# Two-block transformer kernel: sixteen v blocks taken for one dense tile between the gate batches, and fetched again for the other tile at the end

**Profiler page.** One profiled execution on the slowest core, in us unless ns is written; L12 is line 12 of the kernel. 1 busy time (PEld: TensorE's weight loads), 2 busy tenths in 40 slices (PEclk: granted clock), 3 DMA queues, 4 the chain that ended last, 5 costly groups with the idle time before them and its releaser, 6 DMA issues.

```text
span 2863.0 us, 32244 instructions
## 1 busy us (share of the span) xinstructions
PE 2716.7 (95%) x12062; PEld 2057.0 (72%) x12062; DVE 1595.0 (56%) x3064; ACT 937.4 (33%) x1684; POOL 1362.7 (48%) x1004
## 2 busy tenths in 40 slices
PE   8989999998999899999998789999999999999996
PEld 7856888776888678888777678888888864444442
DVE  1033044476314343440224757999999999756667
ACT  3275343655424333222334433111113670000001
POOL 4432444566446234444352436645446664645445
PEclk9999999999999999999999899999999999999999
DMA  5321233332244136663331035999999849999998
GB/s 164 104 58 30 74 105 92 113 102 70 102 141 145 53 93 194 206 185 123 78 105 38 30 110 205 377 409 408 409 409 385 318 146 409 409 411 409 410 409 327
DMA packets 219373, 598.85 MB, mean 209 GB/s; under 512 B 22337, under 2 KB 47314, under 8 KB 218834
## 3 DMA queue, kind: packets, MB, share of 16 engines
q1 hardware_dynamic: 135280, 300.70, 30.7%
q0 software_dynamic: 75968, 275.81, 24.9%
q10 hardware_dynamic: 7970, 20.28, 2.2%
HBM read 584.84 MB, written 7.41 MB: 207 GB/s over the span
## 4 chain that ended last, share of the span: by engine, by line
PE 72%; DMA 11%; DVE 9%; POOL 3%; ACT 2%; issue 2%; POOLq 0%; DVEq 0%; ACTq 0%; SPq 0%
PE ps L1893 14%; PE ps L1373 14%; PE ps L1374 13%; PE ps L1375 13%; DMA rows<-in_v,expert 6%; DMA rows<-in_u,expert 5%; DVE ps L2597 2%; PE ps L1882 2%; DVE rows L2583 2%; PE ps L1339 1%; POOL wlo L1148 1%; PE ps L1912 1%; PE ps L1472 1%; POOL rows L1279 1%; PE ps L1559 1%
## 5 line engine op out<-in xcount | busy, mean ns | idle before, releaser
L1148 POOL TENSOR_TENSOR wlo<-wraw,whi 128x1024 fp32r<-128x1024 f32 x258 | 627.3, 2442 | 799.5 <-ACT whi L614 709.8
L614 ACT ACTIVATE whi<-wraw 128x1024 fp32r<-128x1024 f32 x258 | 270.0, 1058 | 693.0 <-PE ps L1375 593.4
L1928 PE MATMUL ps<-stream,hg 128*128 128x512 f32 x1024 | 441.7, 594 | 7.8 <-DMA stream<-in_v 7.0
L1893 PE MATMUL ps<-haff,stream 128*128 128x256 f32 x2048 | 445.6, 379 | 2.2 <-ACT stg L1038 2.2
L1373 PE MATMUL ps<-hhi,whi 128*128 128x512 f32 x1088 | 428.4, 394 | 15.6 <-DVE hlo L2059 8.7
L1893 PEld LDWEIGHTS ps<-haff,stream 128*128 128x128 f32 x2048 | 388.0, 190 | 53.8 <-ACT stg L1038 2.4
L1375 PE MATMUL ps<-hhi,wlo 128*128 128x512 f32 x1088 | 425.5, 391 | 0.0
L1374 PE MATMUL ps<-hlo,whi 128*128 128x512 f32 x1088 | 425.3, 391 | 0.0
L1279 POOL DMA_INDIRECT rows<-in_u,expert x256 | 275.6, 1077 | 239.8 <-DVE hid L2583 122.4
L1928 PEld LDWEIGHTS ps<-stream,hg 128*128 128x128 f32 x1024 | 195.2, 191 | 253.6 <-issue 244.8
L2583 DVE CUSTOM_DVE_ANT_0 rows<-rows,h_s 128x1024 f32<-128x1024 f32 x256 | 318.4, 1247 | 83.4 <-DMA rows<-in_u,expert 83.2
(11 more groups left out here) (485 smaller groups left out, 4331.8 us busy)
## 6 DMA issues: line engine op xcount, KB each, us to landing
stream<-in_ut SPq DMA_DIRECT2D x128, 512.0 KB, 6.8
stream<-in_v SPq DMA_DIRECT2D x128, 512.0 KB, 6.8
wraw<-in_w_in SPq DMA_DIRECT2D x96, 512.0 KB, 3.6
wraw<-in_w_ada SPq DMA_DIRECT2D x48, 512.0 KB, 4.1
wraw<-in_w_gu SPq DMA_DIRECT2D x88, 256.0 KB, 3.7
wraw<-in_w_down SPq DMA_DIRECT2D x22, 512.0 KB, 3.5
decs<-acs_kept ACTq DMA_DIRECT2D x16, 512.0 KB, 3.6
wraw<-in_w_br_ssm SPq DMA_DIRECT2D x16, 512.0 KB, 3.5
```

What stands on the lines that cost most here:

```text
L614: act.activation(whi[:, n % WSLOTS, 0:kn, :], wraw[:, n % WSLOTS, 0:kn, :], ACT.Copy).then_inc(w_hi, 1)
L1148: pool.tensor_tensor(wlo[:, n % WSLOTS, 0:kn, :], wraw[:, n % WSLOTS, 0:kn, :], whi[:, n % WSLOTS, 0:kn, :].bitcast(F32), ALU.subtract).th ...
L1893: ins = pe.matmul(ps[:, n % 2, 0:ND], stream[j][:, k, :], haff2[:, 1, k, :], start=k == 0, stop=k == KD - 1)
L1928: ins = pe.matmul(ps[:, 2 * i + half, :], hg[:, n, P * i:P * i + P], stream[j][:, 4 * half:4 * half + 4, :], start=n == 0, stop=n == NKEYS ...
```

**Timings so far.**

| | us |
|---|---|
| time, median of three runs (lowest, highest) | 2867.69 (2867.66, 2868.34) |
| the profiled execution, span | 2863.0 |
| TensorE matmul busy | 2716.7 (95%) |
| VectorE busy | 1595.0 (56%) |
| ScalarE busy | 937.4 (33%) |
| GpSimd busy | 1362.7 (48%) |
| matmuls of the v blocks (L1928), 1024 records, 8 a block | 441.7 |
| DMA bytes, mean rate | 598.85 MB, 209 GB/s |

**Computes.**

```python
def peer_ffn(h, wq, subkeys, u, v):
    ...
    expert = jnp.take_along_axis(cand_i, best_pos, axis=-1)
    gates = jax.nn.softmax(best_v, axis=-1).astype(h.dtype)
    ...
    def block(args):
        xb, eb, gb = args
        ub = jnp.take(u, eb, axis=0)
        hid = jax.nn.gelu(jnp.einsum('tkd,td->tk', ub, xb), approximate=False) * gb
        vb = jnp.take(v, eb, axis=0)
        return jnp.einsum('tk,tkd->td', hid, vb)
    return lax.map(block, (xs, es, gs)).reshape(B, S, D)
# then: x = x + gate2 * peer_ffn(...), and a last rms_norm
```

**Patch.** The last sixteen v blocks (112 to 127) are taken out of order. As soon as the gates of the first dense tile (batches 20 to 31) are mixed, TensorE multiplies one of these blocks with that tile alone, two matmuls, and then makes two gate batches of the other tile, sixteen times. Blocks 0 to 111 follow for both tiles, and at the end blocks 112 to 127 are fetched a second time and multiplied with the second dense tile alone. So 144 v blocks are fetched, and 128 of them behind the gate stretch.

Banks 0 and 1 hold sums from the start, so the gate batches of the stretch use banks 2, 6 and 7, and TensorE takes no gathered rows there: its sixteen rows of the stretch (PE_HOLE) and their diagonals are gone, and VectorE takes these rows, eight of them between the batches of the stretch (ROW_AFTER), eight behind it. TensorE's 19 rows at the end stay.

```diff
--- before.py
+++ after.py
@@ -80,19 +80,20 @@
 HOT_DVE, HOT_ACT, HOT_POOL = (0,), (1, 2), (3,)
 GELU_AT = {4: 0, 21: 1, 30: 2, 49: 3, 69: 4, 88: 5, 110: 6, 117: 7}
 HOLE = TOPK * MIX_AFTER[0] + MIX_AFTER[1] + 1
-PE_HOLE = [divmod(HOLE + r, TOPK) for r in range(TOPK)]
+HALF_GATES = P // 4
+LAG = 16
+V_ORDER = [(n, (0,)) for n in range(NKEYS - LAG, NKEYS)] + [(n, (0, 1)) for n in range(NKEYS - LAG)] + [(n, (1,)) for n in range(NKEYS - LAG, NKEYS)]
 PE_TAIL = [(b, k) for b in (29, 30, 31) for k in range(11 if b == 29 else 1, TOPK, 2)]
 PE_TAIL[-2:] = [(31, TOPK - 2), (31, TOPK - 1)]
-PE_ROWS = PE_HOLE + PE_TAIL
+PE_ROWS = PE_TAIL
 PE_BLOCKS = sorted({b for b, _ in PE_ROWS})
 DVE_ROWS = [(b, k) for b in range(len(BLOCKS)) for k in range(TOPK) if (b, k) not in PE_ROWS]
 FIRST_DVE = {b: min(k for c, k in DVE_ROWS if c == b) for b in range(len(BLOCKS))}
 DIAGS, POOL_HOTS = 4, 4
 ENDS = (0, 2, 3, 1)
 NA = 4 * AHEAD
-HOLE_HALF = {AHEAD + 3 + 5 * x // 4: x for x in range(2 * TOPK)}
-HOLE_DIAG = {AHEAD + 4 + 5 * (2 * r + 1) // 4: r + DIAGS for r in range(TOPK - DIAGS)}
-HOLE_NEXT = [AHEAD + 7 + 5 * (2 * r + 1) // 4 for r in range(14)]
+ROW_AFTER = list(range(HALF_GATES + 3, ND // 4, 4))
+HOLE_NEXT = [m + 4 for m in ROW_AFTER if m + 4 < ND // 4]
 
 
 C_IDENT, C_NEGGE, C_NEGONE, C_LE, C_GT, C_ONE = (P * i for i in range(6))
@@ -430,7 +431,7 @@
             return b if b < AHEAD else b - 1
 
         def gate_bank(b):
-            return ((2, 6, 7) if b < AHEAD else (2, 0, 1))[b % 3]
+            return (2, 6, 7)[b % 3]
 
         def b4(bank, n=4):
 
@@ -565,7 +566,7 @@
                 for src, dst, width in segments:
                     sp.dma_start(wraw[:, n % WSLOTS, 0:kn, dst:dst + width], src).then_inc(landed[n % WSLOTS], 16)
             sp.wait_ge(tr_ready, KD * 5)
-            for m in range(2 * NKEYS):
+            for m in range(NKEYS + len(V_ORDER)):
                 if m < STREAM:
                     sp.wait_ge(w_hi, plain_before[max(range(m, NCHUNK, WSLOTS)) + 1])
                 else:
@@ -577,9 +578,10 @@
                 if m < NKEYS:
                     tile = a["ut"][m]
                 else:
-                    tile = a["v"][P * (m - NKEYS):P * (m - NKEYS) + P, :]
+                    first = P * V_ORDER[m - NKEYS][0]
+                    tile = a["v"][first:first + P, :]
                 sp.dma_start(stream[m % STREAM][:].rearrange("p a b -> p (a b)"), tile).then_inc(landed[m % STREAM], 16)
-                if m == NKEYS + 64:
+                if m == NKEYS + LAG + 64:
                     sp.wait_ge(x_spilled, 48)
                     sp.dma_start(xf[:], x_kept).then_inc(x_landed[0], 16)
                     sp.dma_start(gate2f[:], gates_kept[1:2, :].broadcast_to((P, D))).then_inc(x_landed[0], 16)
@@ -1116,8 +1118,6 @@
                     hots(n - AHEAD_FROM + 2)
             for b in range(AHEAD, ND // 4):
                 hots(b)
-                if b == AHEAD:
-                    row_diags(PE_HOLE[:DIAGS])
             for h in range(len(GELU_AT), PEER_HEADS):
                 row_gelu(0, h)
             for h in range(PEER_HEADS):
@@ -1913,22 +1913,24 @@
 
             pe.wait_ge(s("hg_ready"), NKEYS)
             pe.wait_ge(s("late_mixed"), 1 + NKEYS - AHEAD_FROM)
-            for b in range(AHEAD, ND // 4):
+            for b in range(AHEAD, HALF_GATES):
                 gate_batch(b)
-                if b in HOLE_HALF:
-                    ins = row_half(HOLE_HALF[b] // 2, HOLE_HALF[b] % 2)
-                    if HOLE_HALF[b] % 2:
-                        ins.then_inc(s("pe_row_used"), 1)
-            pe.wait_ge(s("mixed"), ND // 4)
-            for n in range(NKEYS):
-                j, count = tile_count(NKEYS + n)
+            pe.wait_ge(s("mixed"), HALF_GATES)
+            for m, (n, tiles) in enumerate(V_ORDER):
+                j, count = tile_count(NKEYS + m)
                 pe.wait_ge(landed[j], count)
-                for i in range(2):
+                if m == LAG:
+                    pe.wait_ge(s("mixed"), ND // 4)
+                for i in tiles:
+                    of_tile = [k for k, (_, t) in enumerate(V_ORDER) if i in t]
                     for half in range(2):
                         ins = pe.matmul(ps[:, 2 * i + half, :], hg[:, n, P * i:P * i + P], stream[j][:, 4 * half:4 * half + 4, :],
-                                        start=n == 0, stop=n == NKEYS - 1)
+                                        start=m == of_tile[0], stop=m == of_tile[-1])
                 ins.then_inc(s("v_mm"), 1)
-            for r in range(len(PE_HOLE), len(PE_ROWS)):
+                if m < LAG:
+                    for b in range(HALF_GATES + 2 * m, HALF_GATES + 2 * m + 2):
+                        gate_batch(b)
+            for r in range(len(PE_ROWS)):
                 ins = row_half(r, 0)
                 if r == len(PE_ROWS) - 1:
                     ins.then_inc(s("pe_row_used"), 1)
@@ -2583,8 +2585,6 @@
                     v.tensor_tensor_reduce(rows[j][:], rows[j][:], h2_s[:, t, :], 1.0, 0.0, ALU.mult, ALU.add, hid[:, n:n + 1]).then_inc(row_used, 1)
                     return
                 if k == FIRST_DVE[b] and b in PE_BLOCKS:
-                    if b == PE_HOLE[0][0]:
-                        head_weights(t, h).then_inc(s("wrow_ready"), 1)
                     v.wait_ge(s("wrow_ready"), PE_BLOCKS.index(b) + 1)
                 elif k == 0:
                     link(head_weights(t, h))
@@ -2648,13 +2648,6 @@
                 if b + 1 == AHEAD:
                     gate_matrices()
 
-            def hole_diagonal(r):
-
-                b, k = PE_HOLE[r]
-                n = TOPK * BLOCKS[b][2] + k
-                v.wait_ge(s("pe_row_used"), r - DIAGS + 1)
-                v.tensor_scalar(diag[:, r % DIAGS, :], ident, wrow[:, n:n + 1], None, ALU.mult).then_inc(s("diag_ready"), 1)
-
             def own_sums(t):
 
                 v.wait_ge(row_used, 1 + max(n for n, (b, k) in enumerate(DVE_ROWS) if BLOCKS[b][:2] == ("v", t)))
@@ -2666,7 +2659,7 @@
                     v.wait_ge(x_landed[0], 64)
                     link(v.tensor_tensor(yout[:, 0, :], h2_s[:, 0, :], gate2f[:], ALU.mult))
                     return
-                v.wait_ge(s("v_mm"), NKEYS)
+                v.wait_ge(s("v_mm"), 1 + max(m for m, (_, tiles) in enumerate(V_ORDER) if t - 2 in tiles))
                 acc = ps[:, 2 * (t - 2):2 * (t - 2) + 2, :].rearrange("p a b -> p (a b)")
                 link(v.tensor_tensor(yout[:, t, :], acc, gate2f[:], ALU.mult))
 
@@ -2697,16 +2690,14 @@
 
             def gate_matrices():
 
-                later_weights(PE_HOLE[-1][0])
                 v.wait_ge(s("hg_ready"), NKEYS)
                 hots(AHEAD)
                 for m in range(AHEAD, ND // 4):
                     if m + 1 < ND // 4:
                         hots(m + 1)
                     mix(m)
-                    if m in HOLE_DIAG:
-                        hole_diagonal(HOLE_DIAG[m])
-                v.wait_ge(s("pe_row_used"), TOPK)
+                    if m in ROW_AFTER:
+                        next_row()
 
             between_rows = {**{divmod(AHEAD_ROW + 2 * b, TOPK): partial(batch_ahead, b) for b in range(AHEAD)}, divmod(AHEAD_ROW - 2, TOPK): first_ahead,
                             (26, 15): lambda: later_weights(29), (27, 15): lambda: later_weights(30),
@@ -2727,9 +2718,6 @@
             for h in range(2, PEER_HEADS):
                 top_keys(0, h, between=next_row)
             for b, (kind, t, h) in enumerate(BLOCKS):
-                if b == MIX_AFTER[0] + 1:
-                    next_row()
-                    next_row()
                 if b in TOP_AFTER:
                     q = TOP_AFTER[b]
                     top_keys(*TOP_ORDER[2 * q], between=next_row)
@@ -2743,7 +2731,6 @@
                         between_rows[done]()
                 if (kind, t, h) == ("v", 0, PEER_HEADS - 1):
                     link(v.tensor_copy(h2_s[:, 0, :], own_sums(0)))
-                    link(v.tensor_tensor(h2_s[:, 0, :], h2_s[:, 0, :], row_sums(1), ALU.add))
             link(add_tile(1, own_sums(1)))
             for half in range(2):
                 c = slice(512 * half, 512 * half + 512)
```

**Predicted.** The prediction took DMA bytes to bound the kernel behind the gate stretch and VectorE to pace the stretch; 4 us (stretch) + 10 (eight rows) + 3 (end) = +17 us, 2884 us, 8 in 10 within 2873 to 2896.

**Outcome.** Change in run time: +0.83%.

The changed kernel takes 2890.49 us (median; 2887.0 to 2894.28), the kernel before 2867.97 beside it: ratio 1.0083, 95% interval 1.007 to 1.0095. It is 0.8% slower, 22.5 us. The profiled execution took 2887.0 us, its span is 2885.0 against 2863.0.

What follows compares the result with a forecast made beforehand.

Steps and rivals of the forecast that it cites:

- Bytes bind behind the stretch: After the gate stretch, DMA bytes bound the kernel: each 512 KB v block or gathered row takes 1.28 us at 408 GB/s.
- The second fetch gives back what the first one took from the idle DMA: Idle DMA in the gate stretch fetches sixteen v blocks, but they are fetched again, so 128 block fetches still lie behind.
- TensorE's 27 us do not count: Behind the stretch, TensorE loses 16 half blocks of 1.7 us, 27 us, which does not limit.
- v finished some 20 us earlier: At the kernel's end, v is done some 20 us sooner, while about 60 rows are left instead of 33.
- The strongest way to the other side: The end hangs on TensorE finishing v, so the 27 us count: 2845 us; chance of any faster outcome 0.07.
- Eight rows behind the stretch cost 8 x 1.28 = 10 us: Eight gathered rows move behind the gate stretch, adding 10 us of full DMA.
- The stretch grows by 4 us: Gate stretch: VectorE's rows less diagonals +6 us, a handover perhaps 1 us, vanishing small waits 3 us back: +4 us.
- its rows less its diagonals: In the gate stretch, VectorE loses twelve diagonals of 0.329 us and gains eight rows of 1.29 us: +6 us.
- a handover: In the gate stretch, TensorE waits for the first half's gates, costing perhaps 1 us.
- small waits that would go: In the gate stretch, small waits disappear and give 3 us back.
- 32 matmuls of 0.86 us: TensorE's work in the gate stretch stays equal, 32 matmuls of 0.86 us.
- VectorE alone at the end costs 3 us: After v, the first thirty rows run on VectorE alone, starting 1.39 us apart instead of 1.28: +3 us.

**Why the forecast of a slower kernel was right, and where its parts were not.**

The main cause of the 22.5 us: behind the gate stretch this kernel is bound by DMA bytes, and the change moved eight more gathered rows of 512 KB there (10.0 us, which came back when these rows were taken in the stretch); the stretch itself grew by 10.5 us, as VectorE took eight rows of 1.28 us for TensorE there, and it and TensorE waited longer for each other. What it gained, 27 us of TensorE's time behind the stretch, was worth nothing.

**Bytes bind behind the stretch: right.** The forecast argued from 408 GB/s with DMA at 1.02. Without the second fetch of the sixteen v blocks (8.4 MB, 20 us at 409 GB/s), and with TensorE's work the same, the changed kernel fell from 2890.5 to 2871.3 us, 17 to 19 us allowing for the kernel before that was timed beside each. With the fetches kept and the sixteen blocks' matmuls cut to one short one each it stayed at 2889.0 us. The Trainium skill, "DMA: Bandwidth & Descriptors", section "Specifications", puts the ceiling of the 16 DMA engines at 435 GB/s and the limit of one core at HBM at about 358. The trace shows 409 for hundreds of microseconds, under the first and above the second, and the measurement decides. The Trainium skill, "Perfetto Trace Analysis", section "Roofline", states that a single active core can pull more than 358 GB/s and is bounded by its 16 DMA engines. By that rule the trace agrees: their busy share is 1.03 there.

**The second fetch gives back what the first one took from the idle DMA: right.** The forecast put 128 block fetches behind the stretch in both kernels; the traces have 124 in both, as four are fetched ahead of it, and the same holds. With the early v blocks undone and only the rows moved, the time behind the stretch was 525.9 us, with them 525.2. Had the early blocks spared it bytes, it would have fallen with them.

**TensorE's 27 us do not count: right.** In the changed kernel the last v matmul starts at 2794.3 us, 434.5 behind the stretch's end; in the kernel before at 2797.6, 448.3 behind it. The forecast had v finished some 20 us earlier; it was 3.3, or 14 counted from the stretch's end, because TensorE, with half the work per block at the end, waited for the stream. The group of v matmuls behind the stretch, 2360 to 2885 us (busy, mean, idle before and its releasers):

```profile
L1927 PE MATMUL ps<-stream,hg 128*128 128x512 f32 x960 | 418.1, 596 | 17.5 <-DMA stream<-in_v 16.7 <-DVE hg L2626 0.9
```

Behind v it stood still until its rows came: the windows from 2800 to 2820 us have no TensorE record at all. The strongest way to the other side, that v's end sets the kernel's end (2845 us), needed exactly this to count, and it did not.

**Eight rows behind the stretch cost 8 x 1.28 = 10 us: right, and measured.** Behind the stretch 258 row gathers start instead of 251. With all sixteen rows done inside the stretch the time behind it fell from 525.2 to 515.2 us, within 1.5 us of the kernel before.

**The stretch grows by 4 us: wrong, it was 10.5.** The forecast took VectorE for the engine that paces the gate batches, counted its rows less its diagonals, +6, put 1 us to a handover, and took 3 us off for small waits that would go. VectorE's work did grow about as counted (8 x 1.28 = 10.2, less 3.9 of diagonals, is 6.3). Two things were missed.

The first is that TensorE already had no time left. In the kernel before it was busy 10.00 of 10 us in the window from 2310 to 2320 us, from which the forecast read VectorE's 9.60, and in all five windows from 2290 to 2340. An own batch of VectorE, with nothing to wait for, comes every 1.49 us in the changed kernel; in the kernel before 24 of the 43 intervals between `mix` starts are 1.70 to 1.75 us, which is one matmul of 0.86 and one gate batch of 0.89 on TensorE. So TensorE had little time to make good what a row on VectorE would hold it up. The waits that the forecast let go grew instead, on both engines. The gate matmuls and `mix`, 2275 to 2362 us, before:

```profile
L1882 PE MATMUL ps<-hot,hot 128*128 128x128 f32 x264 | 39.4, 287 | 3.4 <-POOL hot_pool L1287 2.8 <-DVE hot L2619 0.6
...
L2626 DVE TENSOR_TENSOR hg<-hg,ps 128x512 f32<-128x512 f32 x44 | 30.1, 685 | 5.2 <-PE ps L1882 4.5
```

and after:

```profile
L1882 PE MATMUL ps<-hot,hot 128*128 128x128 f32 x264 | 39.3, 286 | 12.3 <-DVE hot L2619 9.9 <-issue 2.4
...
L2626 DVE TENSOR_TENSOR hg<-hg,ps 128x512 f32<-128x512 f32 x44 | 30.1, 683 | 10.8 <-PE ps L1882 10.8
```

VectorE waited 10.8 us for gates instead of 4.5, and TensorE 9.9 us for VectorE's one-hot matrices instead of 0.6 (6.3 of the 9.9 after 2294 us).

The second is the shape of TensorE's work, which the forecast compared as a sum, "32 matmuls of 0.86 us" either way. Before, a matmul of 0.86 us stood between two gate batches; now two stand in a row ahead of two batches, 1.72 us in which VectorE gets no gates. The longest pieces of the changed kernel's chain of waits there alternate between the two engines (start us, us, what):

```profile
2338.47 1.16 PE ps L1882 x8
2339.63 1.72 PE ps L1927 x4
2341.34 0.91 PE ps L1882 x8
2344.41 1.20 DVE ps L2597
```

The starts of `mix` show where it goes. At the handover, where TensorE waits for the first half's gates and then has two matmuls to do, two of them are 3.65 us apart instead of 1.5: 2 us, where the forecast had 1. Behind it the intervals mostly repeat in fours: 1.46, 2.64 with a row in it, 1.45, and 2.49 with a wait of 0.96 for TensorE. With all sixteen rows in the stretch the fourth is 2.64 too: the row stands where the wait was. This is why eight further rows cost the stretch only about 2 us. With matmuls and batches split up one by one, VectorE's wait fell to 6.8 us, but the stretch, from its first `mix` to its last, only from 82.3 to 80.3 us (81.9 to 82.4 in four kernels with the same stretch). So the pairing is shown to be one cause, of about 2 us. With the rows moved and no early v blocks the stretch was 5.9 us longer than before (7.8 by its `mix`), but at a granted clock of 0.86 where the other kernels had 1.00, so how the rest divides between rows and early blocks stays open.

**VectorE alone at the end costs 3 us: not borne out.** Rows there do start 1.39 us apart, and the changed kernel has 1.5 us more behind the stretch than its eight rows explain; of the rows, 59 were left when the last v matmul began, as forecast, but 39 and not 33 in the kernel before. But with nine of those rows given to TensorE the kernel took 2890.7 us, the same within 5 us, so no run shows this term; what the 1.5 us are stays open.

So the direction and the 10 us of bytes were foreseen; the sum (+17 forecast, +22.5 measured) had the stretch too small by 6.5 us and the end too large by about 1.5.

**What to carry to other kernels.**

Filling an idle DMA stretch pays only if it leaves fewer bytes for the stretch that is bound by bytes: fetching early what must be fetched again later moves none, however much matmul time it takes out. Count what leaves the bound part in the currency of that part (here 512 KB is 1.28 us, a row or a v block alike), and what enters a stretch in the currency of its own bound engine. And where two engines hand small batches to each other through few buffers, the order of the pieces matters as well as their sum; ask also whether the other engine has time to catch up, as TensorE here, busy 10.00 of 10 us before the change, had not. Waits in such a loop can be used: eight more rows cost about 2 us there instead of 10.

**What the runs showed of the hardware.**

TensorE's granted clock, between 0.83 and 1.00 from 2800 to 2850 us in the kernel before, read 0.50 (1.2 GHz) from 2800 to 2820 us in the changed kernel, where TensorE had nothing to do, and 0.68 in the 10 us in which its rows began. With nine more rows given to TensorE, its first four matmuls of them (eight records) took 6.60 us in a window at 0.66; at the full clock four take 3.4 (0.86 each, as in the gate stretch of the kernel before). The Trainium skill, "TensorE: Matmul & The Clock Gate", section "Part 1: The HAM clock gate", describes these two levels, 1.2 GHz when idle and 2.4 GHz when busy; the windows of this trace agree. Behind v it cost the outcome little that can be seen: the eight rows and the stretch explain 20.5 of the 22 us. A clock below full also showed while TensorE had work. With the rows moved and no early v blocks, TensorE was busy 7.31 and 7.43 of 10 us in the two windows from 2280 us, at 1.00, and the next five windows, to 2350 us, read 0.83, 0.83, 0.72, 0.94 and 0.83. With the early v blocks between the batches it was busy 53.95 of 61 us from 2294 us, at 1.00.

VectorE's records overlap. One gate batch is 0.684 + 0.680 + 0.355 us by its groups, 1.72 in all, but in the first twelve batches of the changed stretch `mix` starts, from the third interval on, every 1.45 to 1.50 us (2286.49, 2287.99, 2289.48, 2290.98).
